# Factor products on four array tiles, and a last inverse level that VectorE writes home across partition halves

## The diff under test

The products of `products_am` now send the odd chunks of each head to the other half of the output partitions. All products of one kind come first, into one bank for each head, and then all of the other kind, in the banks of even and odd chunks; VectorE gets three signals in place of two and makes the masked x of both halves before the low triangles. During the inverse the odd chunks of a head stay in the other partition half. The last level, in place of one addition of 128x512, has four additions of 64x256, of which two bring an odd chunk back to its own half (by way of `zb`), two drains, and one copy of 64x256.

```diff
--- before.py
+++ after.py
@@ -368,6 +368,7 @@
 
         hs = lambda hh: slice(64 * hh, 64 * hh + 64)
         qs = lambda hh, c: hs(hh if c % 2 == 0 else 1 - hh)
+        ps = lambda hh, c: c - c % 2 + hh
         xs = lambda hh, c: c - c % 2 + (c + hh) % 2 if c < NC else c
         both = lambda x: x.rearrange("p a t -> p (a t)")
         SC = slice(448, 512)
@@ -772,13 +773,16 @@
                     pe.wait_ge(s["a_k"], j + 1)
                     pe.wait_ge(s["r_ev"], 3 * j + 3)
                     pe.wait_ge(s["v_ev"], 3 * j + 2)
+                    for c in range(NC):
+                        for hh in range(2):
+                            mm = pe.matmul(bank[MB[hh]][qs(hh, c), CW * (c // 2):CW * (c // 2) + CW], bk[hs(hh), c, 0, :], ar[hs(hh), c, 0, :], start=True, stop=True)
+                    mm.then_inc(s["b_am"], 1)
                     for sub in range(2):
                         for i in range(8):
                             c = 8 * sub + i
                             for hh in range(2):
-                                pe.matmul(bank[EB[sub]][hs(hh), CW * i:CW * i + CW], ar[hs(hh), c, 0, :], bk[hs(hh), c, 0, :], start=True, stop=True)
-                                o = CW * (xs(hh, c) - 8 * sub)
-                                mm = pe.matmul(bank[MB[sub]][hs(hh), o:o + CW], bk[hs(hh), c, 0, :], ar[hs(hh), c, 0, :], start=True, stop=True)
+                                mm = pe.matmul(bank[(EB, OB)[i % 2][sub]][qs(hh, c), CW * (i // 2):CW * (i // 2) + CW], ar[hs(hh), c, 0, :], bk[hs(hh), c, 0, :],
+                                               start=True, stop=True)
                         mm.then_inc(s["b_am"], 1)
 
                 def inverse_part(j, h):
@@ -797,14 +801,14 @@
                             c = 8 * sub + i
                             o = slice(CW * (i // 2), CW * (i // 2) + CW)
                             for hh in range(2):
-                                mm = pe.matmul(bank[(EB, OB)[i % 2][sub]][qs(hh, c), o], alow[hs(hh), c, :], x[hs(hh), xs(hh, c), :], start=True, stop=True)
+                                mm = pe.matmul(bank[(EB, OB)[i % 2][sub]][hs(hh), o], alow[qs(hh, c), c, :], x[qs(hh, c), ps(hh, c), :], start=True, stop=True)
                     else:
                         pe.wait_ge(s["b_zev"], PER["z"] * j + 2 * lv + sub + 1)
                         for i in range(8):
                             c = 8 * sub + i
                             o = slice(CW * (i // 2), CW * (i // 2) + CW)
                             for hh in range(2):
-                                mm = pe.matmul(bank[(EB, OB)[xs(hh, c) % 2][sub]][hs(hh), o], xb[qs(hh, c), c - c % 2 + hh, :], zb[qs(hh, c), c, :], start=True, stop=True)
+                                mm = pe.matmul(bank[(EB, OB)[hh][sub]][qs(hh, c), o], xb[hs(hh), xs(hh, c), :], zb[hs(hh), c, :], start=True, stop=True)
                     mm.then_inc(s["b_" + kind], 1)
 
                 def yout(c, hh):
@@ -1423,13 +1427,18 @@
                 def first_parts(j):
                     cs = lambda sub: slice(8 * sub, 8 * sub + 8)
                     x = xa[j % 2]
+                    two = lambda y, sub: y[:, cs(sub), :].rearrange("p (m o) t -> p m o t", o=2)
+                    over = lambda b, c0: g.banks[:, b:b + 2, c0:c0 + 4 * CW].rearrange("p o (m t) -> p m o t", t=CW)
+                    br2 = lambda m: m.unsqueeze(1).unsqueeze(1).broadcast_to([128, 4, 2, CW])
+                    dve.wait_ge(s["b_am"], 3 * j + 1)
+                    dve.drain()
                     for sub in range(2):
-                        dve.wait_ge(s["b_am"], 2 * j + sub + 1)
+                        dve.tensor_tensor(two(x, sub), over(MB[0], 4 * CW * sub), br2(g.m_level[:, 0, :]), ALU.mult)
+                    for sub in range(2):
+                        dve.wait_ge(s["b_am"], 3 * j + 2 + sub)
+                        dve.tensor_tensor(two(alow, sub), over(EB[sub], 0), br2(g.m_low[:, 0, :]), ALU.mult)
                         if sub == 0:
                             dve.drain()
-                        dve.tensor_tensor(x[:, cs(sub), :], b3(bank[MB[sub]], 8), br(g.m_level[:, 0, :], 8), ALU.mult)
-                        dve.tensor_tensor(alow[:, cs(sub), :], b3(bank[EB[sub]], 8), br(g.m_low[:, 0, :], 8), ALU.mult)
-                        dve.drain()
                         dve.tensor_tensor(x[:, cs(sub), :], x[:, cs(sub), :], br(g.m_eye[:, :], 8), ALU.add).then_inc(s["b_init"], 1)
 
                 def inverse_out(j, h):
@@ -1442,6 +1451,18 @@
                     if kind == "z":
                         mask = g.m_level[:, lv + 1 if lv < 4 else 6, :].unsqueeze(1).unsqueeze(1).broadcast_to([128, 4, 2, CW])
                         end = dve.tensor_tensor(cs(zb), made, mask, ALU.mult)
+                    elif lv == 4:
+                        x = xa[j % 2]
+                        place = lambda o: slice(8 * sub + o, 8 * sub + 8, 2)
+                        new = lambda o: g.banks[:, EB[sub] + o, 0:4 * CW].rearrange("p (m t) -> p m t", t=CW)
+                        low, high = hs(0), hs(1)
+                        dve.tensor_tensor(zb[low, place(0), :], x[high, place(0), :], new(0)[high], ALU.add)
+                        dve.tensor_tensor(x[low, place(0), :], x[low, place(0), :], new(0)[low], ALU.add)
+                        dve.drain()
+                        dve.tensor_tensor(x[high, place(0), :], x[low, place(1), :], new(1)[low], ALU.add)
+                        dve.tensor_tensor(x[high, place(1), :], x[high, place(1), :], new(1)[high], ALU.add)
+                        dve.drain()
+                        end = dve.tensor_copy(x[low, place(1), :], zb[low, place(0), :])
                     else:
                         end = dve.tensor_tensor(cs(xa[j % 2]), cs(xa[j % 2]), made, ALU.add)
                     end.then_inc(s["b_" + kind + "ev"], 1)
```

## The computation

```python
def _wkv_step(S, inp):
    r_t, w_t, k_t, v_t, a_t, b_t = inp
    sa = jnp.einsum('bhvk,bhk->bhv', S, a_t)
    S = S * w_t[:, :, None, :] + sa[..., None] * b_t[:, :, None, :] + v_t[..., None] * k_t[:, :, None, :]
    y = jnp.einsum('bhvk,bhk->bhv', S, r_t)
    return S, y
...
    xs = tuple(jnp.moveaxis(t, 1, 0) for t in (r_h, d_h, k_h, v_h, -kk, kk * a_h))
    S_fin, ys = lax.scan(_wkv_step, wkv_state.astype(jnp.float32), xs)
```

## Baseline

| | us |
|---|---|
| median of 3 runs | 1551.65 (1547.06 to 1552.47) |
| profiled execution, span | 1547.5 |
| TensorE matmul busy in the span | 1472.6 (95%) |
| VectorE busy in the span | 641.6 (41%) |
| ScalarE busy in the span | 457.6 (30%) |
| span from 85 to 455 us, which holds the four inverses | 370.00 |
| TensorE / VectorE busy in it | 355.84 / 199.03 |
| TensorE on L779 and L781 in it, one of four stages, each line | 3.85 |

### One profiled run, no edit

How to read it: one execution, slowest core, us unless ns; L and a number is a source line. 1 busy time by engine, 2 the same in 40 slices (tenths; PEclk the granted TensorE clock), 3 DMA queues, 4 the chain that set the end, 5 groups by cost and what they waited for, 6 DMA issues and landing times. The chain is left out here.

```text
span 1547.5 us, 31641 instructions
## 1 busy us (share of the span) xinstructions
PE 1472.6 (95%) x13452; PEld 989.4 (64%) x13452; DVE 641.6 (41%) x1489; ACT 457.6 (30%) x971; POOL 53.9 (3%) x57
## 2 busy tenths in 40 slices
PE   7999999999998998999999999999999999997998
PEld 4566675675674576767776745555868778763443
DVE  5565456455543235253443432337341111113664
ACT  4524346246232325041331411122111111112344
POOL 0000000000000000000000000001100101002110
PEclk9999999999998999999999999999999999998999
DMA  6100101101101255353453490034999999995221
GB/s 210 31 30 4 43 18 59 44 5 45 58 12 59 87 166 221 126 206 151 166 192 126 178 358 37 28 134 154 391 351 374 377 375 378 375 394 169 96 91 48
DMA packets 58881, 246.18 MB, mean 159 GB/s; under 512 B 8544, under 2 KB 19312, under 8 KB 48880
## 3 DMA queue, kind: packets, MB, share of 16 engines
q1 hardware_dynamic: 48192, 207.73, 36.2%
q0 software_dynamic: 6176, 22.02, 4.5%
q10 hardware_dynamic: 4368, 14.36, 2.4%
HBM read 209.87 MB, written 29.76 MB: 155 GB/s over the span
## 5 line engine op out<-in xcount | busy, mean ns | idle before, releaser
L535 PE MATMUL banks<-h,w 128*128 128x352 f32 (+1 forms) x528 | 173.2, 476 | 0.0
L535 PEld LDWEIGHTS banks<-h,w 128*128 128x128 f32 x528 | 96.3, 190 | 55.4 <-issue 2.6
L2302 PEld LDWEIGHTS banks<-cache,we 128*128 128x128 f32 x1088 | 123.4, 192 | 11.8 <-issue 7.2
L2302 PE MATMUL banks<-cache,we 128*128 128x96 f32 (+1 forms) x1088 | 124.7, 275 | 3.4 <-DVE cache L2640 3.4
L2640 DVE COPY cache<-banks 128x512 f32<-128x512 f32 (+1 forms) x54 | 31.6, 627 | 219.3 <-PE banks L2281 219.0
L2945 PE MATMUL banks<-we,unT 128*128 128x512 f32 x256 | 111.6, 593 | 1.4 <-DVE unT L2879 1.4
L2224 PE MATMUL banks<-cache,mixed 128*128 128x512 f32 x256 | 111.5, 593 | 1.0 <-PEq L1603 1.0
L1665 PE MATMUL banks<-h,w 128*128 128x352 f32 (+1 forms) x288 | 88.4, 469 | 0.0
L2945 PEld LDWEIGHTS banks<-we,unT 128*128 128x128 f32 x256 | 47.9, 190 | 59.3 <-issue 57.7
L2224 PEld LDWEIGHTS banks<-cache,mixed 128*128 128x128 f32 x256 | 48.0, 190 | 58.5 <-issue 58.5
L2324 PE MATMUL banks<-we,gated 128*96 128x512 f32 (+2 forms) x192 | 79.5, 595 | 0.0
(11 more groups left out here) (459 smaller groups left out, 2461.3 us busy)
## 6 DMA issues: line engine op xcount, KB each, us to landing
we<-in_weg SPq DMA_DIRECT2D x24, 1024.0 KB, 16.0
we<-in_weu SPq DMA_DIRECT2D x24, 1024.0 KB, 20.1
we<-in_wed SPq DMA_DIRECT2D x24, 1024.0 KB, 21.3
cache<-in_vcj SPq DMA_DIRECT2D x4, 5120.0 KB, 15.8
cache<-in_kcj SPq DMA_DIRECT2D x3, 5120.0 KB, 15.9
cache<-in_weg SPq DMA_DIRECT2D x8, 1024.0 KB, 15.8
cache<-in_weu SPq DMA_DIRECT2D x8, 1024.0 KB, 19.2
cache<-in_wed SPq DMA_DIRECT2D x8, 1024.0 KB, 19.9
```

What stands on the lines that cost most here:

```text
L535: mm = pe.matmul(out[:, 0:w], w3[:, KIND[q], kd, :], g.uT[:, kd, a:a + w], start=(kd == 0), stop=(kd == KD - 1))
L2302: mm = pe.matmul(bank[6 + u % 2][:, 128 * (2 * a + f):128 * (2 * a + f) + CAPS[e]], weights[load_of[e] % NW][a][:, k, 128 * f:128 * f + 12 ...
```

## On the chip

Change in run time: +1.1%.

The changed kernel takes 1567.95 us (median of 4 runs, 1564.36 to 1570.64) against 1550.41 us before (median of 4, 1547.06 to 1552.47). The ratio is 1.0108, with a 95% interval of 1.0087 to 1.0129: about 17 us slower. The profiled executions are 1568.7 and 1547.5 us, 21.2 us apart, because the one of before is the shortest of its runs and the one after is the longest of its own; so the traces are used for places and parts, and the medians for totals.

A forecast was written before the change was run, and what follows sets the result against it. TensorE was taken to bound the kernel where the change acts, except at short hand-overs to VectorE and ScalarE. The terms -6.6 + 7.2 + about 1 gave 1 to 2 us more: 1553 us, range 1547 to 1558.

The forecast's parts named there:

- The products' gain: Last stage's 128 product records go from 3.9 to 2.2 us; each of four stages starts 1.65 us sooner, -6.6 us.
- VectorE's first masks: VectorE's six first operations, about 4 us, still end under the following 5.4 us projection, so nothing new is waited for.
- The last level: End of the inverse: chain of about 1.9 us, 1.2 us more, twice a stage; +7.2 us over three interleaved stages.
- The first stage: Last level in the first stage, where other slots stand between: 0 to 2.4 us more.
- The forecast's worst case: Products keep 30 ns, half-partition operations with drain take 0.7 us: 5.6 us a stage, about 1574 us; slower had chance 0.07.

## Afterwards

### Why the prediction was wrong

The forecast was 1 to 2 us more, 1553 us, in a range of 1547 to 1558 us; the kernel took 1567.95 us, 17.5 us more than the 1550.41 us beside it. The main cause is the last level of the inverse on VectorE, which became a chain of five small operations where there was one. It makes TensorE wait about 12 us longer in the four stages together, and those waits drop TensorE's clock to half for some microseconds each, which costs 7 to 10 us again. The long last level alone, put into the kernel before, took 1572.12 us against 1550.95 us. The changed kernel with the single addition put back, which leaves out the way home of the odd chunks and so computes with the wrong matrices behind the inverse, took 1544.98 us, and its first attention projection at the end of the last inverse started at 445.8 us, against 451.9 us before.

- **The products' gain was right.** Forecast were 3.9 us down to 2.2 us for the 128 records of a stage, 6.6 us in all. Measured were 3.89 down to 2.03 us, which is 1.86 us, four times 7.4 us, and 6.0 us at the end of the kernel in the run with the single addition. Records on the same tile followed one another at 30 ns, records that go round four tiles at 16 ns. The forecast had read its 17.5 ns from a row of weight loads (32 in 0.56 us), and the matmuls came out close to it.
- **VectorE's first masks stayed hidden,** as forecast: in the first stage they end at 96.4 us and are asked for at 98.7 us.
- **The last level was the right place, and its size was too small.** The forecast had 0.42 us for an operation of 64x256, which is what the trace shows (0.41 to 0.42 us). It also let the two operations of a pair overlap, for a chain of 1.9 us. They don't overlap: one starts 0.43 us after the other, and 0.49 us where a drain stands between. From the start of the chain to the state update behind it 2.17 us pass, where the single addition had 0.60 us. That is 1.57 us more for each chain, in place of 1.2 us. From the start of the first chain's matmuls to the projection that waits for the second chain, the three later stages took 2.8, 3.0 and 2.9 us longer (in the second: 223.17 to 228.66 us, against 221.31 to 224.02 us before), where the forecast had 2.4 us.
- **The first stage was mis-sized.** The forecast put 0 to 2.4 us there, since other work stands between. That work ran out: TensorE waited 3.56 us for the end of the chains, against 0.53 us before, which is 3.0 us more. The four direct delays are together about 12 us, where the forecast had 8.
- **The step that failed is one that the forecast did not have: the granted clock.** It was at 1.00 in every stretch of the inverse before, and the sum took each duration at that clock. After the change it was 0.83, 0.89 and 0.93 in the three stretches of 20 to 30 us that hold the ends of the first three inverses, and at half from 467 to about 470.5 us behind the fourth. The part of the clock that is missing, times the length, is 3.4 + 3.3 + 1.8 + 1.7 = 10.2 us. The last level did this through idle time: with the same long chains and TensorE kept busy by matmuls without use, the clock was 1.00 at all four ends, and the kernel took 1560.79 us, 7.2 us less. So the clock costs about 7 us by the run and 10 us at the four ends by the trace. The two can't be matched closely: the 10 us count all the time at half clock, also where TensorE waits for something else, and the run with the filled waits differs early in the last stage too, where its half clock is shorter (next point).
- **One more fall of the clock is not explained.** From about 436 to 443 us, early in the last stage and 20 us ahead of its last level, the changed kernel is at half clock too, which is 3.4 us of missing clock (1.7 us in the run with the filled waits). The forecast didn't have it either, and its cause stays open (last heading).
- **The forecast's worst case had a wrong mechanism.** It named 1574 us, if the products kept their old rate and each small operation took 0.7 us with its drain. Neither happened.

Up to the first attention projection the parts nearly add up in the two traces: -0.3 us at the start, -7.4 us for the products, +11.7 us for the direct waits (3.0, 2.8, 3.0 and 2.9), +8.5 us for the clock at the first three ends and +3.4 us for the fall early in the last stage are +15.9 us, and measured are +15.1 us (451.9 to 467.0 us). Of the other 6.1 us between the profiled executions, 1.7 us are the half clock behind the fourth inverse, and 3.4 us a stretch of half clock from about 1433 to 1440 us that the trace before doesn't have, in a part that the change doesn't touch; the medians are 17.5 us apart.

The Trainium skill, "TensorE: Matmul & The Clock Gate", section "Part 1: The HAM clock gate", says that the clock has two states, 1.2 and 2.4 GHz, that the slow one is the default, and that activity releases it. The traces agree: matmuls of 0.34 us take 0.48 us behind the waits of 1.47 and 1.72 us, and 0.34 us where the waits are filled. It puts the penalty at the slow time times one half, which is the product that the sum above uses.

The Trainium skill, "VectorE: DVE Perf Modes", section "Two Vector instructions with no wait between them", gives as a model that an instruction whose operands start in another 32-partition quadrant than those of the one before starts only when all earlier ones have finished. The trace agrees: the halves alternate in the chain, and the starts are 0.43 us apart for operations of 0.42 us, while two whole additions of 0.69 us, as they stood in the middle levels of the kernel before, together take 1.27 us, and so start about 0.6 us apart (timeline):

```profile
128.85 1.27 DVE L1446 TENSOR_TENSOR xa<-xa,banks 128x512 f32<-128x512 f32 x2
```

### What to carry to other kernels

When a change lengthens the chain that TensorE waits for, add up the idle time it will have there, not only the delay: a few microseconds of waiting with little work between were followed here, at each of the four places, by 3.4 to 6.8 us at half clock, a loss of the same order again. Cutting one whole operation into pieces on half the partitions makes it no shorter (five pieces of 0.3 to 0.4 us took the place of one of 0.69 us), so a gain in layout has to pay for the way home at the exact point where everybody waits. And to tell lost clock from lost time, fill the wait with matmuls that nobody needs and look at what comes back.

### What the runs showed of the hardware that was not expected

The clock fell although no single wait in the second stage was longer than 1.72 us: two waits of 1.47 and 1.72 us with about half a microsecond of matmuls between them came before it (the first ends at 226.49 us, the second at 228.66 us), where the wait of 0.49 us at that place before had left it at full speed. The same pair of waits was followed by 6.8 us at half clock in the second stage and by 3.4 us in the third.

Operations of VectorE on half the partitions, in alternating halves, don't overlap, even when both inputs and the output lie in one half (0.43 us from start to start, for 0.41 us of duration); a change of half between input and output adds nothing to that.

Early in the fourth stage all five kernels have a gap of 1.6 to 2.5 us in the midst of a row of matmuls, which the profile puts down to nothing it shows (1.56 us before, 1.98 us in the changed kernel, 2.54 us with the waits filled), about 5 us behind a wait of 1.42 us that all of them have too. Half clock followed at once in the changed kernel and in the kernels with the last level alone and with the waits filled, but not before, nor in the one that doesn't move the chunks home, whose gap was 2.25 us. So idle time of this size is not always followed by a fall. What decides that, and what the gap is, was not tried and stays open. With it stays open whether the last level has a part in the changed kernel's fall from 436 to 443 us, some 3.4 us of its loss.
